# Moving VectorE's weight subtraction ahead of the wait for the exponentials, in sliding-window and differential attention

### What does this kernel compute?

```python
def swa_sink_mixer(h, cos, sin, w_in, sinks, w_out):
    q, k, v, gate = jnp.split(h @ w_in, [...], axis=-1)
    ...
    m = jnp.maximum(jnp.max(s, axis=-1, keepdims=True), sink)
    p = jnp.exp(s - m)
    denom = jnp.sum(p, axis=-1, keepdims=True) + jnp.exp(sink - m)
    o = jnp.einsum('bnkgij,bnjkd->bnikgd', p / denom, vb)
    o = o.reshape(b, L, ATT_WIDTH) * jax.nn.silu(gate.astype(f32))
    return o.astype(h.dtype) @ w_out

def diff_attention(h, w_qkv, lq1, lk1, lq2, lk2, subln, w_o, cos, sin, lambda_init):
    ...
        p = jax.nn.softmax(s, axis=-1)
        a = p[:, :, 0] - lam * p[:, :, 1]
        return jnp.einsum('bhqk,bkhe->bqhe', a.astype(v.dtype), v)
```

### Which lines change?

In SWA the subtraction for a later unit moves from behind the normalisation `pn` to a place ahead of the wait for `es`, which ScalarE makes right after the exponentials. In differential attention it moves from the end of the block to a place ahead of the wait for `exp`, in blocks 1, 3 and 4. The same subtractions on the same data are made.

```diff
@@ swa, VectorE, block n of step s
                         v.tensor_tensor(es[:], nm[:], nsg[:], ALU.subtract).then_inc(sem["nm"], 1)
+                        k.low_on_vector(dve, st, st.after(s + 1, n + 2, st.depth))
                         dve.wait_ge(sem["es"], 4 * s + n + 1)
                         do(v.tensor_tensor(rd[:], den[:], es[:], ALU.add))
                         do(v.reciprocal(rd[:], rd[:]))
@@
                         v.tensor_tensor(pn[:, :, k0:2 * P], p[:, :, k0:2 * P], rd[:].unsqueeze(2).to_broadcast([P, 4, w]),
                                         ALU.mult).then_inc(sem["pn"], 1)
-                        k.low_on_vector(dve, st, st.after(s + 1, n + 2, st.depth))
@@ pairs, VectorE, block n of step s
                         v.tensor_scalar(nm[0:nq, :], mx[0:nq, :], -0.125, None, ALU.mult).then_inc(sem["nm"], 1)
+                        if diff and n in (1, 3, 4):
+                            k.low_on_vector(dve, st, st.after(s + 1, n // 2, st.depth))
                         dve.wait_ge(sem["exp"], 10 * s + 2 * n + 2)
                         do(v.reciprocal(rd[0:nq, :], den[0:nq, :]))
@@
                         if diff and norm and n == 0:
                             head_norm(s - 2)
-                        if diff and n in (1, 3, 4):
-                            k.low_on_vector(dve, st, st.after(s + 1, n // 2, st.depth))
```

### Where does the old version spend its time?

The page is one execution under the profiler, slowest core; times in us unless marked ns, Lnnn a source line. Parts: engine busy times, 40 slices in busy tenths (PEclk is TensorE's granted clock), DMA queues, the critical chain, the costliest instruction groups (busy, mean ns, idle before and its releaser), DMA issues. The chain is left out here.

```text
span 2569.0 us, 41123 instructions
## 1 busy us (share of the span) xinstructions
PE 2277.5 (89%) x15376; PEld 1969.5 (77%) x15376; DVE 1487.9 (58%) x2535; ACT 984.0 (38%) x1799; POOL 146.5 (6%) x100
## 2 busy tenths in 40 slices
PE   5988887597997779998999999989788869999998
PEld 4766665385665568885999999977666649999997
DVE  5867776635444456664566663359745445666622
ACT  4433333324444334554444432224344434434322
POOL 1021111100000000000000000022211100000000
PEclk7999998798999789997999999988999969999999
DMA  4532221133320111120233333311101102333331
GB/s 112 135 88 81 78 78 49 33 98 75 66 50 8 50 49 50 52 59 4 83 90 90 90 99 100 81 41 34 50 25 33 41 17 83 90 90 90 103 91 44
DMA packets 361091, 172.06 MB, mean 67 GB/s; under 512 B 67519, under 2 KB 359128, under 8 KB 361000
## 3 DMA queue, kind: packets, MB, share of 16 engines
q1 hardware_dynamic: 360616, 170.28, 24.1%
q0 software_dynamic: 384, 0.58, 0.2%
HBM read 168.68 MB, written 2.16 MB: 67 GB/s over the span
## 5 line engine op out<-in xcount | busy, mean ns | idle before, releaser
L274 PE MATMUL ps<-h_parts,parts 128*128 128x264 f32 (+1 forms) x8672 | 1353.0, 315 | 53.2 <-ACT wide L845 23.1
L274 PEld LDWEIGHTS ps<-h_parts,parts 128*128 128x128 f32 x8672 | 1208.0, 192 | 156.9 <-issue 32.3
L233 ACT ACTIVATE parts<-ring 128x1024 fp32r<-128x1024 f32 (+1 forms) x286 | 311.3, 1093 | 791.5 <-PE ps L274 544.0
L249 DVE TENSOR_TENSOR parts<-ring,parts 128x1024 fp32r<-128x1024 f32 (+1 forms) x257 | 329.5, 1288 | 251.3 <-ACT parts L233 251.1
L274 PE MATMUL ps<-wide_parts,parts 128*128 128x264 f32 (+1 forms) x1152 | 350.7, 304 | 0.0
L274 PE MATMUL ps<-up_hidden,parts 128*128 128x264 f32 x1408 | 257.9, 285 | 1.8 <-PEq L2135 1.8
L274 PEld LDWEIGHTS ps<-wide_parts,parts 128*128 128x128 f32 x1152 | 219.4, 190 | 8.0
L274 PEld LDWEIGHTS ps<-up_hidden,parts 128*128 128x128 f32 x1408 | 217.9, 188 | 2.1 <-issue 2.1
L2118 DVE TENSOR_TENSOR up_u<-ps,norm_rstd 128x264 f32<-128x264 f32 x176 | 75.4, 429 | 162.6 <-PE ps L274 155.2
L241 POOL TENSOR_TENSOR parts<-ring,parts 128x1024 fp32r<-128x1024 f32 x29 | 69.4, 2397 | 1482.2 <-ACT parts L233 1482.2
L1563 PE MATMUL ps<-wide 64*128 64x256 f32 (+5 forms) x384 | 77.3, 487 | 23.0 <-ACT wide L1700 15.8
(11 more groups left out here) (294 smaller groups left out, 2549.5 us busy)
## 6 DMA issues: line engine op xcount, KB each, us to landing
ring<-in_ffn_w_up SPq DMA_DIRECT2D x88, 512.0 KB, 3.7
ring<-in_ssm_w_in SPq DMA_DIRECT2D x48, 512.0 KB, 3.9
ring<-in_ffn_w_down SPq DMA_DIRECT2D x32, 704.0 KB, 4.5
ring<-in_att_w_in SPq DMA_DIRECT2D x48, 256.0 KB, 3.6
ring<-in_da_w_qkv SPq DMA_DIRECT2D x24, 512.0 KB, 3.7
ring<-in_dsa_w_in SPq DMA_DIRECT2D x24, 512.0 KB, 3.7
ssm_prefix<-prefix_rows SPq DMA_DIRECT2D x32, 256.0 KB, 3.3
ring<-in_ssm_w_out SPq DMA_DIRECT2D x16, 512.0 KB, 4.1
```

Of the source, the lines that this page charges most:

```text
L233: self.nc.scalar.activation(self.part(st, u, 0), self.slot(u, st.kt), ACT.Copy).then_inc(self.w_high, 1)
L249: self.nc.vector.tensor_tensor(self.part(st, u, 1), self.slot(u, st.kt), self.part(st, u, 0).bitcast(F32), ALU.subtract).then_inc(self.w_l ...
L274: m = self.nc.tensor.matmul(out, w[:, n], b, start=start and f == j == 0, stop=stop and f == st.kt - 1 and j == 2)
```

### How fast was the old version?

| what | us |
|---|---|
| median of 3 executions (lowest, highest) | 2572.05 (2561.34, 2572.7) |
| the profiled execution: its time | 2570.96 |
| the profiled execution: its span | 2569.0 |
| TensorE busy in the span | 2277.5 (89%) |
| VectorE busy in the span | 1487.9 (58%) |
| ScalarE busy in the span | 984.0 (38%) |
| SWA, 663.5 to 726.5: TensorE busy, granted clock | 59.09 of 63.00, 0.93 |
| SWA, 726.5 to 789.5 | 59.09 of 63.00, 0.97 |
| SWA, 789.5 to 852.5 | 42.50 of 63.00, 0.84 |
| differential attention, 1070 to 1140 | 69.88 of 70.00, 1.00 |
| a projection of SWA at the full clock (24 matmuls, from 728.82) | 5.85 |

### What happened to the run time?

Run time went up by 1.6%.

The kernel after took 2609.53 us (median of 4 executions, 2604.5 to 2613.65), against 2571.77 us for the kernel before (4 executions, 2561.34 to 2572.7). The medians are 38 us apart; the ratio is 1.0155 with a 95% interval of 1.0123 to 1.0188, so the kernel is 32 to 48 us slower. The profiled execution has a span of 2611.7 us, 42.7 more than before.

A forecast was written before the change was run, and what follows sets the result against it. The prediction took TensorE to set the pace in SWA wherever projections run beside the attention. Its terms summed as 2572 + 30 + 12 - 1 = 2613 us, with a range of 2596 to 2628.

The forecast's parts named there:

- The delay: SWA, nine blocks with a later unit to subtract: transposes start some 3.5 us later (3.1 to 3.7), about 30 us.
- The clock: SWA, projection behind each of nine new pauses: slower, as one took 7.41 us instead of 5.85; 1.3 each, 12 us.
- Differential attention: Differential attention: high parts are ready, the 1.2 us subtraction fits VectorE's 1.52 us wait; gain about 1 us.
- The other side: SWA: early high parts let the subtraction fit the 2.1 us wait; about 2570 us; same 0.05, faster 0.02.

### Why was the prediction right, and where one of its steps missed?

**Main cause.** In SWA, VectorE runs its instructions in order, and the change puts an instruction with a late input (the subtraction, whose high part ScalarE makes only after the projection on TensorE has ended) ahead of the normalisation, whose inputs are ready. TensorE stands still for the normalised weights `pn` nine times, 28.7 us in all, and runs at a lower clock behind these pauses. The stage took 240.1 us instead of 198.7. With the subtraction at the same place but one block later, so that its high part was already made, the kernel took 2566.95 us against 2568.68, and the loss was gone. The Trainium skill says under "Engine vs sequencer instructions" of "PSUM — Partial Sum Buffer" that the queues of ScalarE, VectorE and GpSimdE are strict FIFO; by that rule VectorE has to stand still before the subtraction although the exponentials are there, and the trace agrees, with 3.2 us of it in the block looked at (from 756.66, when the last of them, `es`, is done, to 759.83).

**The delay, step by step.** It was forecast that `pn` would come some 3.5 us late in a block, 3.1 to 3.7 elsewhere, 9 times, about 30 us. Measured were nine pauses of 2.92 to 3.42 us, 28.7 us. The forecast was an addition along the new chain by durations from the trace before: end of the projection, high part 1.06, subtraction 1.23, sum and reciprocal 0.4, `pn` 1.23. The delay is a little longer than the pause, as the transposes had started 0.06 to 0.16 us ahead of the recorded end of the matmuls in front of them. With that it was 3.6 us in the first block of a step (three times) and 3.4 in the second (twice). In the four later ones, with 16 matmuls of P·V (the weights by the values) in front, it was 3.0 us, just under the lowest that was forecast. That is 29.6 us in all, so this step held.

**The clock.** 1.3 us in each of nine blocks, 12 us, was forecast. The traces leave 12.7 us beside the pauses, and the busy time of the same matmuls in SWA grew by 14.8 us, 165.6 to 180.4. With most of each pause filled by added matmuls and the waits left in place, that busy time was 162.4 us and the kernel took 2595.19 us, 14 to 17 us less than without them, so the clock's share is shown. Where it falls was forecast wrongly. The forecast said that the projection behind a pause would be slow, as one had been that took 7.41 us instead of 5.85; the 1.3 us were chosen below that difference without a working. Of the seven projections that follow a new pause in the same step, one took longer (6.95 us), and the others 5.83 to 5.87. What ran at the low level were the transposes, mask matmuls and scores directly behind the pause: 1.94 instead of 1.09 us, 1.06 instead of 0.59. From the transposes' start to the projection's it was 4.14 us instead of 2.52, 1.6 us more. So the size was right by luck, from an argument that pointed at other instructions. The granted clock of the first two stretches of 63 us in SWA fell from 0.93 and 0.97 to 0.84 and 0.89, a mix of 2.4 and 1.2 GHz. The Trainium skill says in "TensorE: Matmul & The Clock Gate", Part 1, that the gate that watches TensorE's activity passes four or eight of eight pulses and nothing between; the trace agrees, as the eight transposes behind the new pauses took 1.09 or 1.94 to 1.97 us. One group of eight in the last step took 1.51, which fits a change of level within it.

**Differential attention.** About 1 us of gain was forecast, with no working for its size, since the high parts are ready there and TensorE has no gap. The stage became 1.5 us shorter in the trace, and 1.2 us with that half alone, whose time (2568.03 against 2568.68 us) can't be told from that of the kernel before. The subtraction did fit into VectorE's wait, but with that half alone only 0.64 us of the gain arise in the first seven of the eight steps. The rest is TensorE's clock, which rose earlier in the eighth step, where no subtraction is left (eight matmuls in 1.08 us instead of 1.95). So it is partly luck that the number came out near 1.

**The other side.** It was said that nothing would be lost if the high part came early enough, with an end near 2570 us. It came late in the change, but in the kernel with the subtraction one block later it was early, and that kernel took 2566.95 us against 2568.68, the time of before.

**What the time says.** The forecast added up to 41 us; the medians differ by 38 (32 to 48 by the interval).

### What carries over to other kernels?

An idle stretch of an in-order engine can take work only if that work's own input is there when the stretch begins. So ask of each instruction that is moved up what it waits for, and which engine must first have finished what. The same edit was harmless in the stage where the input had been made earlier, and cost about 40 us in the one where it came after the wait that was to be filled.

And ask first what the filled wait was holding up. Even with the input ready in time, SWA gained nothing, because the result behind the wait was early for TensorE already.

A pause of the busiest engine can cost more than its length: here nine pauses of 28.7 us together cost 41.4.

### What did the hardware show beyond that?

Pauses of one length did not always cost the same. Behind a pause of 1.9 to 2.0 us a projection of 24 matmuls took 7.28, 7.41 and 5.83 us in three steps of the kernel before, and 7.40, 7.43 and 7.39 in the kernel after. Behind two pauses of 3.36 us each the same eight transposes took 1.09 us once and 1.94 the other time. For one block the cost of the clock can't be foretold from the length of the pause; over nine it came out at 1.4 us each (12.7 / 9), or 1.6 by TensorE's busy time (14.8 / 9).

Filling a pause with work that nobody needs made the kernel faster than leaving it idle: 2595.19 against 2609.53 us with three added matmuls in each pause. With six, which outlasted the pauses by 1.9 us in the block looked at, it took 2613.64 us and nothing was gained.
